# Sums of squares by a high and a low single pass, exponents and a copy moved, and the last output pair by halves

**Trace summary.** How to read it: one execution, slowest core, us unless ns; L and a number is a source line. 1 busy time by engine, 2 the same in 40 slices (tenths; PEclk the granted TensorE clock), 3 DMA queues, 4 the chain that set the end, 5 groups by cost and what they waited for, 6 DMA issues and landing times.

```text
span 2588.2 us, 50479 instructions
## 1 busy us (share of the span) xinstructions
PE 2541.3 (98%) x20848; PEld 2519.6 (97%) x20848; DVE 1664.2 (64%) x2861; ACT 1321.2 (51%) x2013; POOL 512.9 (20%) x913
## 2 busy tenths in 40 slices
PE   7999999999999999999999999999999999999997
PEld 6999999999999999999999999999999999999997
DVE  6767768586777765533365566566776656776665
ACT  6555646464554644333344344445665546565663
POOL 1526254352716340000000000100110000110100
PEclk8999999999999999999999999999999999999999
DMA  7656565555646556677755566758986767985563
GB/s 216 184 156 177 145 176 150 164 170 147 195 138 176 146 163 196 181 211 211 204 165 181 182 201 196 244 180 255 313 280 215 220 189 253 315 281 186 164 207 108
DMA packets 445718, 507.38 MB, mean 196 GB/s; under 512 B 21329, under 2 KB 423914, under 8 KB 443066
## 3 DMA queue, kind: packets, MB, share of 16 engines
q1 hardware_dynamic: 417072, 415.43, 53.0%
q0 software_dynamic: 27840, 88.53, 11.2%
q10 hardware_dynamic: 578, 0.19, 0.0%
HBM read 478.16 MB, written 26.49 MB: 195 GB/s over the span
## 4 chain that ended last, share of the span: by engine, by line
PE 92%; DVE 3%; ACT 2%; DMA 1%; issue 1%; DVEq 0%; POOL 0%; ACTq 0%; POOLq 0%
PE bank L701 91%; DVE wlo L1329 1%; ACT whi L1004 1%; DMA raw<-in_w_ffn_down 1%; DVE E L1408 1%; DVE vTok L1475 0%; PE bank L781 0%; DMA raw<-in_w_ple_gate 0%; PE bank L770 0%; DVE cacc L1503 0%; ACT sqr L1237 0%; PE bank L725 0%; DVE xlo L1369 0%; ACT xhi L1297 0%; ACT vTok L1103 0%
## 5 line engine op out<-in xcount | busy, mean ns | idle before, releaser
L701 PE MATMUL bank<-xhi,whi 128*128 128x264 f32 x5520 | 1591.5, 288 | 7.7 <-DVE wlo L1329 4.7
L701 PE MATMUL bank<-xlo,whi 128*128 128x264 f32 x5520 | 1568.6, 284 | 0.0
L701 PE MATMUL bank<-xhi,wlo 128*128 128x264 f32 x5520 | 1566.3, 284 | 0.0
L1329 DVE TENSOR_TENSOR wlo<-raw,whi 128x1024 fp32r<-128x1024 f32 x828 | 1012.9, 1231 | 728.4 <-ACT whi L1004 727.7
L1004 ACT ACTIVATE whi<-raw 128x1024 fp32r<-128x1024 f32 x828 | 871.9, 1058 | 809.5 <-PE bank L701 735.0
L701 PEld LDWEIGHTS bank<-xhi,whi 128*128 128x128 f32 x5520 | 1041.3, 189 | 10.8 <-issue 7.2
L701 PEld LDWEIGHTS bank<-xlo,whi 128*128 128x128 f32 x5520 | 1042.0, 189 | 2.0 <-issue 1.9
L701 PEld LDWEIGHTS bank<-xhi,wlo 128*128 128x128 f32 x5520 | 1038.9, 188 | 0.0
L701 PE MATMUL bank<-ahi,whi 128*128 128x264 f32 x704 | 200.2, 284 | 1.9 <-DVE wlo L1329 1.9
L701 PE MATMUL bank<-ahi,wlo 128*128 128x264 f32 x704 | 200.2, 284 | 0.0
L701 PE MATMUL bank<-alo,whi 128*128 128x264 f32 x704 | 199.7, 284 | 0.0
(11 more groups left out here) (300 smaller groups left out, 1822.1 us busy)
## 6 DMA issues: line engine op xcount, KB each, us to landing
raw<-in_w_in SPq DMA_DIRECT2D x356, 512.0 KB, 4.1
raw<-in_w_ffn_gate SPq DMA_DIRECT2D x88, 512.0 KB, 5.4
raw<-in_w_ffn_up SPq DMA_DIRECT2D x88, 512.0 KB, 4.8
raw<-in_w_ffn_down SPq DMA_DIRECT2D x96, 384.0 KB, 3.5
raw<-in_w_gdn_out SPq DMA_DIRECT2D x64, 512.0 KB, 3.5
chunkS<-in_state_gdn POOLq DMA_DIRECT2D x16, 1024.0 KB, 7.4
raw<-in_w_sconv_out SPq DMA_DIRECT2D x32, 512.0 KB, 3.4
raw<-in_w_o SPq DMA_DIRECT2D x32, 512.0 KB, 4.0
```

The source lines that it names most:

```text
L701: return pe.matmul(out, lhsT, rhs, start=start, stop=stop)
L1329: dve.tensor_tensor(wlo[:, at_ % SPLIT, :, :], raw[:, at_ % RAW, :, :], f32(whi[:, at_ % SPLIT, :, :]), ALU.subtract).then_inc(lo_ready, 1)
```

**Starting point.**

- time, median of 3 runs: 2594.24 us (2591.71 to 2597.14)
- the profiled execution's own time: 2590.02 us, span 2588.2 us
- TensorE busy: 2541.3 us, 98%
- VectorE busy: 1664.2 us, 64%
- ScalarE busy: 1321.2 us, 51%
- GpSimd busy: 512.9 us, 20%
- DMA, mean: 196 GB/s
- granted TensorE clock, mean: 0.994
- chain of waits by engine: TensorE 92%, VectorE 3%, ScalarE 2%

**Task.**

```python
qkv = jax.nn.silu(qkv).astype(jnp.float32)
q = jnp.repeat(l2norm(q.reshape(Bn, T, N_QK_HEADS, HEAD_K)), rep, axis=2)
k = jnp.repeat(l2norm(k.reshape(Bn, T, N_QK_HEADS, HEAD_K)), rep, axis=2)
...
decay = jnp.exp(jnp.where(lower, G[..., :, None] - G[..., None, :], -jnp.inf))
...
o, S = gated_delta_rule(q, k, v, g, beta, s_gdn.astype(jnp.float32))
o = rmsnorm(o, gdn_norm) * jax.nn.silu(z.reshape(Bn, T, N_V_HEADS, HEAD_V).astype(jnp.float32))
...
hn = rmsnorm(h, ple_norm)
h = h + jax.nn.sigmoid(hn @ w_ple_gate) * (p_i.astype(dt) @ w_ple_proj)
...
y_prompt = rmsnorm(hp, final_norm)
```

**Change tried.**

- The sums of squares: ScalarE writes the square twice, once rounded to float32r (sq_hi) and once in float32; VectorE subtracts (q_lo, o_lo, float32r, in place); TensorE adds two float32r passes with a float32r matrix of ones. The steps qsum, qroot, qn, osum, oroot and o stand one piece later; qk and qkt stay.
- The exponents of a group's decay matrix are made by VectorE at piece 31 of the group before, not at piece 0 of its own.
- The copy and square of the first chunk's output (ScalarE) move from behind the state's copy at piece 31 to a step of their own at piece 0 of the next group.
- The end: TensorE takes the last pair tile by tile (all 16 k tiles of the first, then of the second), and the other engines and the transposes follow by tile; the sample rows are scaled by VectorE between the second and third quarter, not by GpSimd, and their store is issued in between.

```diff
-    ones = new("ones", [P, P])
+    ones_r = new("ones_r", [P, P], F32R)
+    ones = ones_r[:, :].bitcast(F32)
...
+    sq_hi = at("sq_hi", [P, NCH, 4 * CH], F32R, sv_at)
+    o_lo = at("o_lo", [P, NCH, 4 * CH], F32R, pt_at)
+    q_lo = at("q_lo", [P, NCH, 4 * CH], F32R, qk_at)
...
-        PE_STEP = {"cur": {5: ("kk",), 10: ("nturn",), 11: ("qsum",), 15: ("qk",), 18: ("tails",), 19: ("vturn",),
+        PE_STEP = {"cur": {5: ("kk",), 10: ("nturn",), 12: ("qsum",), 15: ("qk",), 18: ("tails",), 19: ("vturn",),
                            27: ("pt",), 28: ("pt0",), 29: ("pe0",), 30: ("pf0",), 31: ("s1",)},
-                   "prev": {0: ("ks",), 1: ("t1",), 2: ("pt1",), 3: ("pe1",), 4: ("pf1",), 5: ("o1",), 7: ("osum", "sct")},
+                   "prev": {0: ("ks",), 1: ("t1",), 2: ("pt1",), 3: ("pe1",), 4: ("pf1",), 5: ("o1",), 7: ("sct",), 8: ("osum",)},
                    "first": {6: ("kk",)}}
-        ACT_STEP = {"cur": {1: ("exps",), 5: ("kcopy",), 10: ("qsq",), 11: ("ncopy",), 12: ("qroot",),
+        ACT_STEP = {"cur": {1: ("exps",), 5: ("kcopy",), 10: ("qsq",), 11: ("ncopy",), 13: ("qroot",),
                             19: ("stage",), 20: ("vcopy",), 27: ("t0c",), 29: ("f0c",), 31: ("s1c",)},
-                    "prev": {1: ("t1c",), 3: ("f1c",), 6: ("osq",), 7: ("oroot",), 8: ("sct",)},
+                    "prev": {0: ("o0c",), 1: ("t1c",), 3: ("f1c",), 6: ("osq",), 8: ("sct",), 9: ("oroot",)},
                     "first": {6: ("kcopy",), 7: ("exps",)}}
-        DVE_STEP = {"cur": {0: ("exponents",), 5: ("lt",), 13: ("qn",), 16: ("qkt",), 27: ("mask",), 28: ("e0",),
-                            29: ("ktok",), 30: ("u0",)},
-                    "prev": {0: ("r",), 2: ("e1",), 4: ("u1",), 6: ("s2",), 9: ("o",)},
+        DVE_STEP = {"cur": {5: ("lt",), 11: ("qlo",), 14: ("qn",), 16: ("qkt",), 27: ("mask",), 28: ("e0",),
+                            29: ("ktok",), 30: ("u0",), 31: ("next_exponents",)},
+                    "prev": {0: ("r",), 2: ("e1",), 4: ("u1",), 6: ("s2",), 7: ("olo",), 10: ("o",)},
                     "first": {6: ("exponents",), 7: ("lt",)}}
...
-                    mm(B[4][:, :], ones[:, :], QK[:, 1, :]).then_inc(g["qsum"], 1)
+                    mm(B[4][:, :], ones_r[:, :], sq_hi[:, 0, :], True, False)
+                    mm(B[4][:, :], ones_r[:, :], q_lo[:, 1, :], False, True).then_inc(g["qsum"], 1)
...
-                    mm(B[4][:, :], ones[:, :], PT[:, 0, :])
-                    mm(B[7][:, :], ones[:, :], PT[:, 1, :]).then_inc(g["osum"], 1)
+                    for c in range(NCH):
+                        mm(B[4 + 3 * c][:, :], ones_r[:, :], sq_hi[:, c, :], True, False)
+                        m = mm(B[4 + 3 * c][:, :], ones_r[:, :], o_lo[:, c, :], False, True)
+                    m.then_inc(g["osum"], 1)
...
+                    act.activation(sq_hi[:, 0, :].rearrange("p (b t) -> p b t", b=2), sqk[:, 0:2, 0:T], ACT.Square)
                     act.activation(QK[:, 1, :].rearrange("p (b t) -> p b t", b=2), sqk[:, 0:2, 0:T], ACT.Square).then_inc(g["qsq"], 1)
...
+                elif slot == "o0c":
+                    act.wait_ge(g["s1"], gr + 1)
                     act.activation(vTok[:, 0, :, :].rearrange("p b c -> p (b c)"), bank[6][:, :], ACT.Copy)
+                    act.activation(sq_hi[:, 0, :], bank[6][:, :], ACT.Square)
                     act.activation(PT[:, 0, :], bank[6][:, :], ACT.Square)
...
+                elif slot == "qlo":
+                    dve.wait_ge(g["qsq"], 2 * gr + 1)
+                    dve.tensor_tensor(q_lo[:, 1, :], QK[:, 1, :], f32(sq_hi[:, 0, :]), ALU.subtract).then_inc(g["qsq"], 1)
+                elif slot == "olo":
+                    dve.wait_ge(g["osq"], 2 * gr + 1)
+                    dve.tensor_tensor(o_lo[:, :, :], PT[:, :, :], f32(sq_hi[:, :, :]), ALU.subtract).then_inc(g["osq"], 1)
...
+                    if ph.name == "pgate" and qi == NPB - 1:
+                        for t in range(2):
+                            for i in range(KTS):
+                                pe.wait_ge(lo_ready, piece(ph, it, j + i))
+                                sl = (ph.p0 + j + i) % SPLIT
+                                for k in range(KT):
+                                    kt = KT * i + k
+                                    out = bank[2 * par + t][:, 0:N]
+                                    w = (whi[:, sl, k, t * P:(t + 1) * P], wlo[:, sl, k, t * P:(t + 1) * P])
+                                    mm(out, w[0], xhi[:, kt, :], kt == 0, False)
+                                    mm(out, w[0], xlo[:, kt, :], False, False)
+                                    m = mm(out, w[1], xhi[:, kt, :], False, kt == DTL - 1)
+                                if t == 1:
+                                    m.then_inc(piece_used, 1)
+                            if t == 0:
+                                m.then_inc(half_done, 1)
+                                turn_out(NPB - 2)
+                        continue
...
-            turn_out(NPB - 1)
+            for t in range(2):
+                turn_half(t)
...
+                if q.kind == "pg" and qi == NPB - 1:
+                    for t in range(2):
+                        dve.wait_ge(*((half_done, 1), (piece_used, piece(ph, it, j - 1)))[t])
+                        dve.tensor_tensor(bk[t][:, 0:N], bk[t][:, 0:N], rstd[:, :], ALU.mult).then_inc(pg_scaled, 1)
+                        dve.wait_ge(pg_done, NPB + t)
+                        mine.inc(dve.tensor_tensor(et[:, t, :], et[:, t, :], pp[:, DTL - 2 + t, :], ALU.mult))
+                        mine.settle(dve)
+                        free(dve.tensor_tensor(h[:, DTL - 2 + t, :], h[:, DTL - 2 + t, :], et[:, t, :], ALU.add))
+                    return
...
-                for step, gr in sorted(steps(DVE_STEP, ph, it, j), key=lambda s: s[0] != "exponents"):
-                    gdn(step, gr)
+                for step, gr in steps(DVE_STEP, ph, it, j):
+                    if step != "next_exponents":
+                        gdn(step, gr)
+                    elif gr + 1 < NG:
+                        gdn("exponents", gr + 1)
...
-            pool.wait_ge(rstd_ready, 4)
-            pool.wait_ge(y_gained, NPB)
-            pool.tensor_tensor(yrow[0:NB, BLK, :], yrow[0:NB, BLK, :], rs[0:NB, BLK:BLK + 1].to_broadcast([NB, D]), ALU.mult).then_inc(y_out[BLK], 1)
...
                 dve.tensor_scalar(yrow[:, 1, c], yrow[:, 1, c], rs[:, 1:2], None, ALU.mult).then_inc(y_out[1], 1)
+                if q == 1:
+                    dve.tensor_scalar(yrow[0:NB, BLK, :], yrow[0:NB, BLK, :], rs[0:NB, BLK:BLK + 1], None, ALU.mult).then_inc(y_out[BLK], 1)
```

More of the change, by code:

```diff
@@ L153, in trunk @@
     Tt = new("Tt", [P, NCH, 4 * CH])
+    qk_at = top[0]
     QK = new("QK", [P, NCH, 4 * CH])
     Nn = new("Nn", [P, NCH, 4 * CH])
+    pt_at = top[0]
     PT = new("PT", [P, NCH, 4 * CH])
@@ L271, in trunk @@
         s_in = [sem("s_in0"), sem("s_in1")]
-        s_used, kq_ready, kq_sq, kq_sum, kq_rec, kq_root = (sem(n) for n in ("s_used", "kq_ready", "kq_sq", "kq_sum", "kq_rec", "kq_root"))
+        s_used, kq_ready, smp_sq, smp_sum, smp_rec, smp_root = (sem(n) for n in ("s_used", "kq_ready", "smp_sq", "smp_sum", "smp_rec", "smp_root"))
         kq_prod, kq_dot, d_ready, d_turned, d_rows, d_stored = (sem(n) for n in ("kq_prod", "kq_dot", "d_ready", "d_turned", "d_rows", "d_stored"))
-        so_sq, so_sum, so_rec, so_root, so_done = (sem(n) for n in ("so_sq", "so_sum", "so_rec", "so_root", "so_done"))
+        so_done = sem("so_done")
         n_in = [sem("n_in0"), sem("n_in1")]
@@ L284, in trunk @@
         out_stored, states_shifted = sem("out_stored"), sem("states_shifted")
+        half_done = sem("half_done")
         win = I["w_in"].rearrange("o (k p) n -> p (o k) n", p=P)
@@ L470, in _ @@
                 c = slice(512 * q, 512 * q + 512)
-                for b in range(BLK):
+                for b in (1, 0):
                     sp.wait_ge(y_out[b], q + 1)
                     sp.dma_start(yo[0, b * P:(b + 1) * P, c], yrow[:, b, c]).then_inc(out_stored, 16)
-            sp.wait_ge(y_out[BLK], 1)
-            sp.dma_start(O["y_sample"][:, 0, :], yrow[0:NB, BLK, :]).then_inc(out_stored, 16)
+                if q == 1:
+                    sp.wait_ge(y_out[BLK], 1)
+                    sp.dma_start(O["y_sample"][:, 0, :], yrow[0:NB, BLK, :]).then_inc(out_stored, 16)
             sp.wait_ge(out_stored, 16 * (4 * BLK + 1))
@@ L494, in _ @@
             mine.inc(pool.memset(ident[:, :], 0.0))
-            mine.inc(pool.memset(ones[:, :], 1.0))
+            mine.inc(pool.memset(ones_r[:, :].bitcast(F32), 1.0))
             mine.inc(pool.memset(eps[:, :], EPS))
@@ L726, in turn_out, with turn_half @@
                 m.then_inc(y_turned, 1)
+            def turn_half(t):
+                pe.wait_ge(pair_free[(by["pgate"].q0 + NPB - 1) % 2], (by["pgate"].q0 + NPB - 1) // 2 + 1 + t)
+                if t == 0:
+                    pe.wait_ge(y_gained, NPB - 1)
```

(55 more changed lines are left out.)

**Effect.** The kernel needs nearly the same time, 0.33% more.

The changed kernel took 2603.68 us, median of 7 runs (2601.28 to 2604.78), against 2594.28 us before (7 runs): a ratio of 1.0033 with a 95% interval of 1.0022 to 1.0045. It is slower, by 9.4 us. The profiled execution's span is 2599.7 us, 11.5 us over that of before.

The account below looks back on a forecast made before the run. TensorE, busy 98% of the span, was taken to bound the kernel. Gains of 9.6 + 6.0 + 2.0 + 2 = 19.6 us gave 2574.6 us; predicted 2575 us, range 2569 to 2583.

Parts of the forecast that it names:

- The sum's four terms: Gains for the output and query sums, TensorE's wait, the last pair and the output products: 19.6 us in all.
- cheaper sums: Groups: each sum of squares as two split-type passes saves 0.40 us; three sums in eight groups, 9.6 us.
- a wait behind the exponents: Head of groups: TensorE's 7 waits for VectorE's step behind the exponents should go with exponents a piece earlier, 6.0 us.
- the last pair by halves: Kernel end: first tile done under the second tile's matmuls, so half of 4.0 us goes, 2.0 us.
- the output products: Kernel end: VectorE's four products take 5.01 us beside GpSimd's sample rows; with those on VectorE about 2 us go.
- under matmuls: Groups: three more squares on ScalarE and two subtractions on VectorE, some 2 us on each, hidden behind TensorE's work.
- the 0.03 for slower: Whole kernel: chance given to a slower result, beside 0.91 for faster and 0.06 for within 0.2%.
- a query norm that comes a piece later and too late for its consumer: Strongest way to the other side: 3 us of waiting in each of eight groups, about 2599 us; slower got 0.03.

**Why the prediction was wrong.**

**The main cause.** The change made the kernel 9.4 us slower because it put the steps of both norms one piece later while the matmul that reads the query's product stayed. With four table entries put a piece earlier again (both norms' roots on ScalarE, the products behind them on VectorE) and all else as changed, the kernel took 2576.62 us, 27.1 us less, and both new waits were gone. The entry that counts most is that of VectorE's query product (qn). On its later place the product stands, in VectorE's order, behind the low part of a weight piece whose high part ScalarE writes only after a table load and v's SiLU. With that product put one piece earlier, beside the output norm's steps, the kernel went from 2599.65 to 2574.52 us, and TensorE's wait for it from 21.3 us to nothing. With the query's root put earlier in its place, 12.3 us of that wait stayed (2586.7 us). In the changed kernel itself TensorE waited at two places of one chain: 12.6 us for the query's low part, which stands on VectorE behind the output norm's product and a split held up in the same way, and 8.8 us for the query product.

**The sum's four terms held in total.** The prediction summed 19.6 us of gains: 9.6 us for cheaper sums, 6.0 us for a wait behind the exponents, 2.0 us for the last pair by halves, 2 us for the output products. A kernel that has all of these and none of the new waits, the changed one with the query product and the output norm's steps a piece earlier, ran 20.6 us under the kernel before (2574.52 against 2595.15 us).
- Each sum took 0.46 us for 0.86 us, as forecast from the spacing of the starts. The Trainium skill, on the page "TensorE: Matmul & The Clock Gate", section "Wait — 56ns, not 53.3ns?", gives 215.7 ns from start to start of 512 columns at the higher clock; the trace shows 0.23 us for this type. In whole kernel times the cheaper sums gave 6.5 to 8.6 us for the forecast 9.6: without the new waits the kernel took 2576.62 or 2574.52 us with the cheaper sums, and 2583.09 us with float32 sums on their old steps.
- The wait of 6.0 us behind the exponents left the list. With the float32 sums on their old steps, the moved exponents, copy and end gave 11.4 us together.
- The end gave 3.1 us for the forecast 4: 1.6 us at the last pair, since half the width is not half the time of an instruction (0.44 us for one tile, 0.78 us for two); 2.15 us at the products; and 0.7 us back at the stores.

**The step that failed** is the sentence that ScalarE's squares and VectorE's subtractions lie "under matmuls", together with the 0.03 for slower: the sum has no term for a wait of TensorE for steps that stand a piece later, and gives no reason why there is none. The sentence priced the added busy time, which was harmless indeed: with all of it in place and the steps earlier the kernel took 2576.62 us. It did not price the order; the waits that came of it measured 21.4 us, more than the forecast gain. The prediction even named what happened, a query norm that comes a piece later and too late for its consumer, at 3 us in each of eight groups and 2599 us; 2603.68 us were measured. But it gave that little weight and did not follow the step through the two queues. The trace of before held all that was needed: a 1.04 us split, then the table load of 1.28 us, then the SiLU behind the root; qn right behind that split on VectorE; and 1.0 us between the end of qn (96.25) and the matmul that reads it (97.27). Moving root and qn by a piece puts the split ahead of the root, and the table load and the SiLU ahead of the next split, behind which qn then stands. In the trace after, the root ends 2.7 us later in this first group, and the load and the SiLU take 2.1 us (95.17 to 97.30): qn comes 4.9 us later against 1.0 us of slack, and TensorE waited 4.25 us.

**What the clock added.** The two new waits sum to 21.4 us in the trace; between the spans of the changed kernel (2599.7 us) and the one with those steps earlier (2572.5 us) lie 27.2 us. Behind some of the waits the records show TensorE at a lower granted clock: after the 4.25 us wait of the first group 0.53 and 0.79 in two stretches of 5 us, after two of the waits of about 1.9 us 0.66 and 0.71. The level is the lower of the two, 1.2 GHz for 2.4 GHz, for a part of each stretch: there the 264-column passes start every 0.22 us for 0.12 us. 46 passes at that spacing, and the first group's eight query products in 1.73 us for 0.91 us, make some 5 us, an estimate. Other waits of 1.8 us had no such stretch behind them. Runs with other step places show the same fall behind waits of 2.3 us (0.74), 3.7 us (0.74) and 5.0 us (0.72), and behind a 3.9 us wait for a DMA (0.71). Little of it adds up in the two later groups: TensorE, slower, then came to the query product without the further wait of about 0.9 us, and from the query's sum to that product it was 10.85 us for 10.5 us elsewhere.

**The table loads.** The Trainium skill, page "ScalarE: Activation LUTs", section "What ACT_TABLE_LOAD costs", puts a switch of tables at a load of about 1.28 us and a drain of about 1.38 us. The trace agrees on the load, 1.28 us each, and shows no drain beside it: in the first group the load for v's SiLU starts at 95.17, 0.02 us after the root's last instruction ends, and the SiLU starts 0.01 us after the load. Root and SiLU thus hold ScalarE for three loads, 3.84 us, of which the piece-later order puts the third in front of the next split.

**Open.** The query product alone a piece earlier, with the output norm's steps left late, was not run. The 12.6 us of waits for the low part hang on the output norm's steps, which that entry does not touch, so it would probably not mend the changed kernel by itself; this is argued and not shown. The output norm's steps alone were worth about 4 us.

**What to carry to other kernels.**

A step that is moved in a table of in-order engines is priced by what it then stands behind, on every engine of its chain: read the order of the instructions around the old place and the new, and the slack between its end and its consumer's start. Put a product that another engine waits for ahead of work that itself waits for a third engine. When two waits lie on one chain, taking the first away can hand its time to the second, so only the time of the run says what it was worth.

**What was not expected of the hardware.**

In the kernel before, four output products of 128x512 on VectorE took 5.01 us while GpSimd multiplied 8x2048 values for 3.88 us. Nearly all of the stop fell on one of the four (times in ns: shortest, median, longest):

```profile
L1791 DVE TENSOR_SCALAR yrow<-yrow,rs x4: 473/480/3821, 2577.5 to 2582.1; 128x512 f32<-128x512 f32 x4
```

That one ran from 2577.95 to 2581.77, GpSimd's product from 2577.60 to 2581.48. After the change, with GpSimd idle there, the same four took 1.74 us, and the 8x2048 product 1.27 us on VectorE itself. The prediction took the four to stop for the whole 3.88 us and to need 1.1 us themselves; the stop was 3.3 us (5.01 less 1.74), though GpSimd's product covers 8 of 128 partitions. The fall of the granted clock after waits of about 2 to 4 us was not expected either.
